# The block transposes of a triangular inversion, moved from VectorE to TensorE and ScalarE

**Profile.** How to read it: one execution, slowest core, us unless ns; L and a number is a source line. 1 busy time by engine, 2 the same in 40 slices (tenths; PEclk the granted TensorE clock), 3 DMA queues, 4 the chain that set the end, 5 groups by cost and what they waited for, 6 DMA issues and landing times.

```text
span 589.4 us, 11310 instructions
## 1 busy us (share of the span) xinstructions
PE 562.9 (96%) x4579; PEld 431.1 (73%) x4579; DVE 259.9 (44%) x622; ACT 192.8 (33%) x409; POOL 183.1 (31%) x126
## 2 busy tenths in 40 slices
PE   8999999999999999999999999989999999978894
PEld 7988887999999888666789997556566656644541
DVE  6698543782258333765421174223223323221126
ACT  6655455622124523356444312111111211110113
POOL 3443434273567534333552101111211111210021
PEclk9999999999999999999999999999999999999998
DMA  8866543422220310016989588999999999999986
GB/s 333 350 206 175 165 149 87 140 73 74 72 61 15 97 52 33 2 33 275 402 251 392 215 332 312 410 425 426 425 424 428 422 427 423 425 425 426 415 331 233
DMA packets 32083, 152.67 MB, mean 259 GB/s; under 512 B 8759, under 2 KB 12511, under 8 KB 25376
## 3 DMA queue, kind: packets, MB, share of 16 engines
q1 hardware_dynamic: 27360, 143.77, 63.2%
q0 software_dynamic: 4528, 8.15, 3.7%
q10 hardware_dynamic: 144, 0.03, 0.0%
HBM read 143.78 MB, written 16.27 MB: 272 GB/s over the span
## 4 chain that ended last, share of the span: by engine, by line
PE 76%; DMA 14%; DVE 4%; issue 2%; ACT 1%; POOL 1%; SPq 0%; DVEq 0%; POOLq 0%; ACTq 0%
PE bank L792 33%; PE bank L839 8%; DMA w<-in_expert_w_dram 8%; PE bank L1226 7%; DMA xg<-h2d,tok 6%; PE bank L1185 5%; PE bank L1200 5%; PE bank L817 2%; PE bank L1124 2%; PE bank L1138 2%; PE bank L1118 1%; PE bank L1238 1%; PE bank L1094 1%; PE bank L943 1%; PE bank L1010 1%
## 5 line engine op out<-in xcount | busy, mean ns | idle before, releaser
L1555 POOL TENSOR_TENSOR wlo<-raw,whi 128x1024 fp32r<-128x1024 f32 (+1 forms) x24 | 59.2, 2467 | 79.4 <-ACT whi L1255 75.3
L1682 POOL DMA_INDIRECT yd<-oy,dst x15 | 15.2, 1011 | 163.2 <-DVE oy L2217 152.5
L1200 PE MATMUL bank<-w,xT 128*64 128x256 f32 x512 | 58.1, 380 | 4.0 <-DMA w<-in_expert_w_dram 4.0
L1226 PE MATMUL bank<-w,hidT 128*64 128x512 f32 x256 | 58.5, 598 | 1.4 <-ACT hidT L1532 1.4
L1185 PE MATMUL bank<-w,xT 128*64 128x256 f32 x512 | 58.1, 380 | 1.7 <-issue 1.7
L792 PE MATMUL bank<-wlo,hHi 128*128 128x256 f32 (+2 forms) x192 | 55.9, 291 | 0.0
L1185 PEld LDWEIGHTS bank<-w,xT 128*64 128x64 f32 x512 | 36.9, 137 | 26.0 <-issue 10.1
L1200 PEld LDWEIGHTS bank<-w,xT 128*64 128x64 f32 x512 | 36.5, 137 | 22.9 <-DMA w<-in_expert_w_dram 4.9
L2195 DVE SCALAR_TENSOR_TENSOR hid<-bank,slot,sa 128x256 f32<-128x256 f32 x16 | 10.8, 673 | 93.1 <-issue 90.6
L792 PE MATMUL bank<-whi,hHi 128*128 128x256 f32 (+1 forms) x176 | 50.4, 287 | 0.0
L792 PE MATMUL bank<-whi,hLo 128*128 128x256 f32 (+1 forms) x176 | 49.6, 282 | 0.0
(11 more groups left out here) (385 smaller groups left out, 1146.3 us busy)
## 6 DMA issues: line engine op xcount, KB each, us to landing
w<-in_expert_w_dram SPq DMA_DIRECT2D x43, 2048.0 KB, 20.3
raw<-in_w_in_dram SPq DMA_DIRECT2D x24, 512.0 KB, 4.0
w<-in_expert_w_dram SPq DMA_DIRECT2D x10, 1024.0 KB, 7.8
yd<-zt SPq DMA_DIRECT2D x8, 512.0 KB, 5.1
yt<-yd SPq DMA_DIRECT2D x4, 1024.0 KB, 8.1
raw<-in_w_in_dram SPq DMA_DIRECT2D x6, 520.0 KB, 5.5
xt<-in_turned_dram SPq DMA_DIRECT2D x4, 512.0 KB, 6.8
X<-in_x_dram SPq DMA_DIRECT2D x4, 512.0 KB, 10.4
```

What stands on the lines that cost most here:

```text
L1200: m = pe.matmul(pb[7][r, 0:FF], xT[:, c, r], w3[u % 4][:, e, c * FF:(c + 1) * FF], start=(c == 0), stop=(c == KC - 1), skip_group_check=True)
L1226: m = pe.matmul(pb[5 + n][r, :], hidT[:, c, r], w2[s][:, n, (2 * e + c) * 512:(2 * e + c + 1) * 512], start=(c == 0), stop=(c == 1), skip_ ...
L1555: pool.tensor_tensor(low_of(g), raw_of(g), high_of(g).bitcast(F32), ALU.subtract).then_inc(wlo_done, 1)
L1682: pool.indirect_dma_start(yd.ap()[:, :], bass.IndirectOffsetOnAxis(ap=dst_i[o][:, 0:1].bitcast(U32), axis=0), oy[o][:, :], None, bounds_ch ...
```

**Timings so far.**

| | us |
|---|---|
| median of 3 runs | 593.03 (591.3 to 593.56) |
| profiled execution | 591.3, span in the trace 589.4 |
| TensorE matmuls busy | 562.9 (96%) |
| VectorE / ScalarE / GpSimd busy | 259.9 (44%) / 192.8 (33%) / 183.1 (31%) |
| chain that ended last, by engine | PE 76%, DMA 14%, DVE 4%, issue 2% |

**Reference program.**

```python
def gated_delta_rule(q, k, v, g, beta):
    C = GDN_CHUNK                      # 64; SEQ = 512, GDN_HEADS = 4, GDN_HEAD_DIM = 128
    ...
    decay = jnp.where(incl, jnp.exp(jnp.where(incl, diff, 0.0)), 0.0)
    kb = kc * bc
    lower = jnp.where(strict, jnp.einsum("bhnid,bhnjd->bhnij", kb, kc) * decay, 0.0)
    a_mat = lower + jnp.eye(C, dtype=F32)
    rhs = jnp.concatenate([vc * bc, kb * jnp.exp(gc)[..., None]], axis=-1)
    sol = lax.linalg.triangular_solve(a_mat, rhs, left_side=True, lower=True, unit_diagonal=True)
    u0, w = sol[..., :dv], sol[..., dv:]
    ...
```

**Change tried.** The initial `Xc` is no longer made by VectorE's transpose of `Uc`, but by TensorE (a matmul of `Uc` with the identity `id64`, task `xt`) and a ScalarE copy out of PSUM. In levels 1 to 4 `Uc` is no longer VectorE's transpose of the `Xc` of the level before; TensorE turns `Xc` by matmuls with `id64` (`UT`, after Y and before Xp), and ScalarE copies it out. Level 5 had such a `UT` already and keeps it. Behind granules 18 and 25 ScalarE splits its next weight after the `xt` copies instead of before. The semaphore `gate_exp` is split in two.

```diff
--- before.py
+++ after.py
@@ -96,10 +96,12 @@
 AFTER[15] += [("ssT", 0), ("dec", 0), ("dec", 1)]
 AFTER[16] += [("ss", 1), ("kt", 0), ("kt", 1), ("ssT", 1), ("kt", 2), ("ktv", 0), ("ktv", 1), ("ktv", 2), ("decx", 0)]
 AFTER[17] += [("kt", 3), ("ktv", 3), ("prep", 0)]
+AFTER[18].append(("xt", 0))
 for _i in range(LEVELS):
     AFTER[18 + _i].append(("lv", 0, _i))
 AFTER[23] += [("dec", 2), ("dec", 3), ("decx", 2)]
 AFTER[24] += [("fin", 0), ("prep", 2)]
+AFTER[25].append(("xt", 1))
 for _i in range(LEVELS - 1):
     AFTER[25 + _i].append(("lv", 1, _i))
 AFTER[26].append(("silu",))
@@ -142,10 +144,12 @@
                 b.append(task)
             elif task[0] == "prep":
                 b += [(n, task[1] + i) for n in ("KK", "QK") for i in range(2)]
+            elif task[0] == "xt":
+                b += [("XT", 2 * task[1]), ("XT", 2 * task[1] + 1)]
             elif task[0] == "lv":
                 _, pr, lv = task
                 b += [("Y", 2 * pr, lv), ("Y", 2 * pr + 1, lv)]
-                if lv == LEVELS - 1:
+                if lv:
                     b += [("UT", 2 * pr, lv), ("UT", 2 * pr + 1, lv)]
                 b += [("Xp" if lv < LEVELS - 1 else "Up", 2 * pr + i, lv) for i in range(2)]
             elif task[0] == "fin":
@@ -414,10 +418,10 @@
         ssx_done = sem("ssx_done"); first_low = sem("first_low"); xlo_done = sem("xlo_done"); tok_scaled = sem("tok_scaled"); ssx_dve = sem("ssx_dve"); hhi_done = sem("hhi_done")
         act_self = sem("act_self"); dve_self = sem("dve_self"); pool_self = sem("pool_self")
         tap0_done = sem("tap0_done"); silu_done = sem("silu_done")
-        z_in = sem("z_in"); gate_exp = sem("gate_exp"); gates_done = sem("gates_done")
+        z_in = sem("z_in"); gexp_in = sem("gexp_in"); gexp_done = sem("gexp_done"); gates_done = sem("gates_done")
         cum_done = sem("cum_done"); rows_done = sem("rows_done"); cexp_done = sem("cexp_done")
         vb_done = sem("vb_done"); s_bw = sem("s_bw"); s_cB = sem("s_cB"); s_gB = [sem(f"s_gB{t}") for t in range(T)]; xe_done = sem("xe_done")
-        um_low = sem("um_low"); u_turned = sem("u_turned"); sq_done = sem("sq_done"); root_done = sem("root_done"); ss_read = sem("ss_read"); kt_done = sem("kt_done")
+        um_low = sem("um_low"); sq_done = sem("sq_done"); root_done = sem("root_done"); ss_read = sem("ss_read"); kt_done = sem("kt_done")
         d_raw = sem("d_raw"); d_exp = sem("d_exp"); og_done = sem("og_done"); or_done = sem("or_done"); ds_ready = sem("ds_ready")
         di_ready = sem("di_ready"); qg_ready = sem("qg_ready")
         uinit = sem("uinit")
@@ -876,19 +880,20 @@
                         for t in (k[1], k[1] + 1):
                             tk = slice(t * P, (t + 1) * P)
                             four((what, t), lambda h, o: mm(o, kT[:, h, tk], right[:, h, tk]))
+                elif k[0] == "xt":
+                    for t in (2 * k[1], 2 * k[1] + 1):
+                        pe.wait_ge(uinit, t + 1)
+                        blocks(("XT", t), lambda h, r, o: mm(o, Uc[t % 2][r, h, :], id64[r, :]))
                 elif k[0] == "lv":
                     _, pr, lv = k
                     for i in range(2):
                         t = 2 * pr + i
-                        if lv:
-                            wait_read(pe, ("Xp", t, lv - 1))
-                        else:
-                            pe.wait_ge(uinit, t + 1)
+                        wait_read(pe, ("Xp", t, lv - 1) if lv else ("XT", t))
                         if lv < LEVELS - 1:
                             blocks(("Y", t, lv), lambda h, r, o: mm(o, Nm[i][r, h, r], Xc[i][r, h, :]))
                         else:
                             blocks(("Y", t, lv), lambda h, r, o: mm(o, Nm[i][UP, h, DN], Xc[i][UP, h, :]), (DN,))
-                    if lv == LEVELS - 1:
+                    if lv:
 
                         for i in range(2):
                             blocks(("UT", 2 * pr + i, lv), lambda h, r, o: mm(o, Xc[i][r, h, :], id64[r, :]))
@@ -898,7 +903,7 @@
                         if lv == LEVELS - 1:
                             pe.wait_ge(um_low, t + 1)
                         elif lv:
-                            pe.wait_ge(u_turned, 2 * (LEVELS - 2) * pr + 2 * (lv - 1) + i + 1)
+                            wait_read(pe, ("UT", t, lv))
                         if lv < LEVELS - 1:
                             blocks(("Xp", t, lv), lambda h, r, o: mm(o, Uc[i][r, h, :], Yc[i][r, h, :]))
                         else:
@@ -1359,10 +1364,10 @@
                 if k[0] == "evac":
                     evac(k[1])
                 elif k[0] == "gates":
-                    act.wait_ge(gate_exp, 1)
+                    act.wait_ge(gexp_in, 1)
                     act.activation(e8, az, ACT.Exp, scale=-1.0)
                     act.activation(eb.rearrange("p (t n) -> p t n", t=T), GAB[:, :, 4:8], ACT.Exp, scale=-1.0)
-                    act.activation(ea, PAL[:, :], ACT.Exp).then_inc(gate_exp, 1)
+                    act.activation(ea, PAL[:, :], ACT.Exp).then_inc(gexp_done, 1)
                 elif k[0] == "gcum":
                     act.wait_ge(cum_done, 2)
                     act.activation(egc, cum[:, 0:16], ACT.Exp)
@@ -1379,11 +1384,21 @@
                         act.activation(Dm[t % 2][:, :, :], Dm[t % 2][:, :, :], ACT.Exp).then_inc(d_exp, 1)
                     if k[1] == 0:
                         decay_rows(0)
+                elif k[0] == "xt":
+                    for t in (2 * k[1], 2 * k[1] + 1):
+                        name = ("XT", t)
+                        wait_full(act, name)
+                        release(act.activation(Xc[t % 2], vb4(name), ACT.Copy), name)
                 elif k[0] == "silu":
 
                     act.wait_ge(z_in, 3)
                     act.activation(mix[:, :, 256:D], mix[:, :, 256:D], ACT.Silu).then_inc(silu2_done, 1)
                     act.activation(PDT[0:1, 0:1], eps[0:1, :], ACT.Exp)
+                elif k[0] == "lv" and 0 < k[2] < LEVELS - 1:
+                    for i in range(2):
+                        name = ("UT", 2 * k[1] + i, k[2])
+                        wait_full(act, name)
+                        release(act.activation(Uc[i], vb4(name), ACT.Copy), name)
                 elif k[0] == "fin":
                     for t in (2 * k[1], 2 * k[1] + 1):
                         for name, dst, sc in ((("wT", t), kbg, -1.0), (("u0", t), vb, 1.0)):
@@ -1398,7 +1413,7 @@
 
             for g in range(GR_IN):
                 plain = g % 2 and GROUPS[g // 2][1] not in CONVN
-                behind = [k for k in AFTER[g] if k == ("fin", 0)]
+                behind = [k for k in AFTER[g] if k[0] == "xt" or k == ("fin", 0)]
                 if g > 1 and g // 2 != GIDX["q1"] and not plain and not behind and (g % 2 or GROUPS[g // 2 - 1][1] not in CONVN):
                     weight_high(act, g + 2)
                 for k in AFTER[g]:
@@ -1786,8 +1801,8 @@
                 dve.tensor_tensor(z8[:, :, 0:4], GAB[:, :, 0:4], dtv, ALU.add)
                 link(dve.tensor_tensor(hv[:, :, 4:8], FFT, fbv, ALU.add))
                 link(dve.tensor_scalar(z8[:, :, 4:8], hv[:, :, 4:8], -1.0, None, ALU.mult))
-                dve.scalar_tensor_tensor(out=az, in0=z8, scalar=-1.0, in1=z8, op0=ALU.mult, op1=ALU.max).then_inc(gate_exp, 1)
-                dve.wait_ge(gate_exp, 2)
+                dve.scalar_tensor_tensor(out=az, in0=z8, scalar=-1.0, in1=z8, op0=ALU.mult, op1=ALU.max).then_inc(gexp_in, 1)
+                dve.wait_ge(gexp_done, 1)
 
                 link(dve.tensor_scalar(dd, e8, 2.0, None, ALU.add))
                 link(dve.reciprocal(sv, dd))
@@ -1886,10 +1901,7 @@
                         j = dve.tensor_tensor(Yc[i][DN, :, :], Nm[i][DN, :, DN], half(const("nM1"), DN), ALU.mult)
                     link(j)
                     for i in range(2):
-                        j = dve.tensor_tensor(Uc[i], Yc[i], id64.unsqueeze(1).broadcast_to([P, NH, HB]), ALU.add)
-                    link(j)
-                    for i in range(2):
-                        dve.transpose(Xc[i], Uc[i]).then_inc(uinit, 1)
+                        dve.tensor_tensor(Uc[i], Yc[i], id64.unsqueeze(1).broadcast_to([P, NH, HB]), ALU.add).then_inc(uinit, 1)
                     for i, t in enumerate(tiles):
                         dve.wait_ge(di_ready, t + 1)
                         wait_full(dve, ("QK", t))
@@ -1907,9 +1919,6 @@
                                 name = (op, 2 * pr + i, lv)
                                 wait_full(dve, name)
                                 release(dve.tensor_tensor(out[i], vb4(name), in1[i], ALU.mult if op == "Y" else ALU.add), name)
-                        for i in range(2 if lv < LEVELS - 2 else 0):
-                            wait_read(dve, ("Xp", 2 * pr + i, lv))
-                            dve.transpose(Uc[i], Xc[i]).then_inc(u_turned, 1)
                     else:
                         for i in range(2):
                             name = ("Y", 2 * pr + i, lv)
```

**After the run.** Slower: a run takes 1.8% more time than it did.

The changed kernel takes 602.52 us (602.05 to 602.74), against 592.26 us of the kernel before in the same comparison: slower by 10.3 us, as the medians of four executions each have it. Over all 15 executions of the changed kernel, which took 602.05 to 605.15 us, the ratio is 1.0183, interval 1.0165 to 1.0202, which is 9.8 to 12.0 us.

What follows compares the result with a forecast made beforehand. The prediction took TensorE, busy 98.7 of 100 us, as the bound: 11.5 us of added matmul groups, minus 0.5 for the covered wait, plus 0.3 for chance waits, made +11.3 us, so 604.3 us, range 602.2 to 606.8.

Steps and rivals of the forecast that it cites:

- TensorE is the bound: From 130 to 230 us TensorE is busy 98.7 of 100 us at full clock, its matmuls almost the whole chain of waits.
- There is no hole in a level for more matmuls: In each level of the block inversion, Y and Xp follow so closely that no more matmuls could hide between them.
- The removed transposes return nothing: 20 VectorE transposes, 7.6 us, run during TensorE's next granule, none ending on the chain; removing them gives back no time.
- The price of a group, 1.15 us: Each added 32-record matmul group, 8 in levels 1 to 4 and 2 XT, costs 1.15 us like Xp; 11.5 us together.
- The pause for VectorE's read of Y, 0.06 us: Between Y and Xp, VectorE's read costs TensorE some 0.06 us, as tile 2 is computed while tile 1 is read.
- 0.5 had been allowed: In the 8 levels the added groups cover the small wait for Y, saving 0.5 us at most.
- Waits for ScalarE, 0.3 us: ScalarE's 20 PSUM copies, about 0.4 us each, are mostly covered by tile 2's matmuls; 0.3 us added for chance waits.
- Later stages swallow nothing: Stages after the mixer start later by the whole +11.3 us, since their loads are released by the mixer's progress.
- The other outcome named: Expert stage, DMA 94% busy after 300 us, is set by unmoved weight loads and swallows the delay: 593 us; same, chance 0.03.

**Why the prediction came near, and where its terms were off.**

The main cause, as measured: the 10 added groups of 32 TensorE records (each 64x64 float32 matmul is two records) stand in a stretch in which TensorE is busy 99% of the time, and each takes 0.94 us there; a pause of 0.29 us in eight of the levels hides 2.3 us of them. The same matmuls alone, with VectorE's transposes kept and no copy of the results, lengthen the stretch of the levels from 100.74 to 107.97 us, 7.2 of the 10.2 us that the change costs. The other 3.0 us are TensorE's waits for ScalarE's copies out of PSUM. Nothing comes back from VectorE.

**TensorE is the bound: right. There is no hole in a level for more matmuls: not quite.** A busy share of 99% counts the time in which a group's last matmul drains, and so hid a pause that is taken up below. Granules and levels alternate on TensorE. The granules stayed at 5.7 to 6.0 us in both kernels, and every level got longer: 2.29 to 3.22 us in levels 1 to 4 (3.38 in two of them), 2.29 to 3.45 in level 0. Undoing only the first turned matrix of each pair gave 599.82 us, undoing only levels 1 to 4 gave 594.10 us. The stretches of these two, 7.9 and 2.4 us over that before, add up to the whole, 10.2.

**The removed transposes return nothing: right.** The 20 transposes of about 420 ns, 7.6 us of VectorE's busy time as two of them overlap, ran while TensorE was in a granule, and none is on the chain of waits of the kernel before. The kernel that adds the matmuls and keeps all transposes has no wait for VectorE in its levels 1 to 3, and its levels are shorter than those of the changed kernel, 2.94 against 3.22 us. The Trainium skill says, in "VectorE: DVE Perf Modes", section "Rules for kernel authors", that the VectorE transpose is the fastest for a transpose of 32x32 within a bank. The runs agree as far as this kernel goes: the two transposes of a level take 0.76 us beside TensorE's path, and the other way takes 0.94 us on it, with two copies beside.

**The price of a group, 1.15 us: too high by a fifth.** This is the mis-sized term. The prediction took the duration of a merged row, from the first matmul's start to the last one's end. But a matmul lasts 220 ns and the next starts long before it ends, so the row holds a drain that the following group overlaps. In the changed kernel the next group's weight loads start 0.92 us after those of the first, with the matmuls alone 0.93 us, and with the UT groups computed twice a level grew from 3.22 to 4.16 us, 0.94 per group. So 10 groups are 9.4 us and not 11.5. That is 29 ns per record on average. The starts are not even: in the Y and UT groups of level 1 they come 6 to 7 and 51 to 52 ns apart in turn, in its Xp group 22 to 23 and 36. The Trainium skill ("TensorE: Matmul & The Clock Gate", section "Back-to-back issue gap") puts the gap of isolated matmuls of 1 to 64 columns at an issue floor of about 25 ns, and says that in a stream of weight loads and matmuls both set the spacing; an estimate by the 25 ns is 32 x 25 = 0.8 us for a group. The trace is near it on average and not from one record to the next.

**The pause for VectorE's read of Y, 0.06 us: too low.** It is 0.27 to 0.29 us in a level, for the same reason: the merged row's drain hid it on the chain. With the matmuls alone a level grew by 2.94 - 2.29 = 0.65 us, 0.29 less than the group's 0.94. From start to start of the weight loads, Y to Xp took 1.20 us in the kernel before and a group without a wait takes 0.93, a pause of 0.27. So the added matmuls did find some cover, 8 x 0.29 = 2.3 us where 0.5 had been allowed.

**Waits for ScalarE, 0.3 us: too low by far.** A copy lasts 0.38 us, and it was argued that the first tile's would be done while the second tile's matmuls run. But only the matmuls' issue hides it, 0.94 us a group, and not the row's 1.15: in level 1 of pair 0 the weight loads of UT, from 139.47 us, are through at about 140.4 (139.47 + 0.94), the first copy runs from 140.21 to about 140.6, and Xp's loads begin at 140.66. So the pause comes back: 3.22 - 2.94 = 0.28 us in six levels, 0.44 us in levels 2 and 4 of pair 1, and 3.45 - 3.22 = 0.23 us in each level 0. That is 1.7 + 0.9 + 0.5 = 3.1 us by level and 3.0 us over the stretch. What makes levels 2 and 4 of pair 1 longer is ScalarE's queue, as in the rows below for level 2, its timeline in the changed kernel: the evacuation of fqT and the weight split stand ahead of the copies, which begin at 216.97 us, 1.84 us after the start of Y at 215.13. In level 4 the evacuation is that of fkT and the copies begin at 234.99. In level 1 of pair 0 they begin 1.66 us after it (138.55 to 140.21), and in level 2 of pair 0, where ScalarE had been idle for 0.42 us, 1.67 us after it (147.66 to 149.33). So in the other levels the split of 1.06 us ahead of the copies costs nothing: the first turned tile is not full any sooner. With every UT group computed twice the pause moved to Xp's second tile and was 0.29 us. Whether UT ahead of Y would cover the copies was not tried.

```profile
215.23 0.60 ACT L1331 ACTIVATE fqT<-bank 128x512 f32<-128x512 f32 x1 [0.40 <-PE bank L796]
216.00 1.06 ACT L1260 ACTIVATE whi_tight<-raw 128x1024 fp32r<-128x1024 f32 x1 [0.17 <-ACT fqT L1331]
216.97 0.67 ACT L1401 ACTIVATE Xm<-bank 128x256 f32<-128x256 f32 x2
```

The three errors nearly cancel: the forecast was 11.5 - 0.5 + 0.3 = 11.3 us, the runs give 9.4 - 2.3 + 3.1 = 10.2 us. That the sum came so near is luck, as the terms were off by 2.1, 1.8 and 2.8 us. Of the 1.8 us between the forecast 604.3 and the measured 602.52, 0.8 come from the kernel before, which took 593.03 us first and 592.26 in the comparison. The measured time is only 0.3 us above the lower end of the stated range, 602.2.

**Later stages swallow nothing: right.** The other outcome named, that the expert stage is set by weight loads that do not move and the time stays at 593 us, did not come. What follows the levels took 359.3 us before and 360.2 after. In the kernels of the experiments it took 358.5 to 361.1 us, so a difference of 0.8 us is not to be read as an effect of the change. What releases the expert weights was not tested.

**What to carry to other kernels.**

Where the matmul engine is the bound, as here, a transpose that runs beside its path on an engine with time to spare is better left there, also if it takes 7.6 us in all; ask what its removal would let start earlier. Price a group of small pipelined matmuls by the distance from its start to the start of the group that follows it without a wait, and not by the length of the merged row: here 0.94 against 1.15 us. Each new handoff through PSUM to another engine wants its own line in the sum: matmuls that fill one engine's pause open a pause for the next one's copy, 0.28 us a level here, 0.44 us where that engine has an evacuation and a weight split ahead of the copy.

**What the runs showed of the hardware.**

- 64x64 float32 matmuls with weight loads take about 29 ns per record on average (0.93 to 0.94 us for 32), at granted clock 1.00, although each record lasts about 220 ns. They start in pairs, 6 to 7 ns apart within a pair and 51 to 52 ns to the next, or 22 to 23 and 36 ns apart in turn in the group behind the wait for ScalarE.
- Doubling the matmuls ahead of a copy did not cover the copy: the pause stayed at 0.29 us and moved from the first of two tiles to the second.
- A chain of waits made of merged rows can hide a pause as long as the drain of the last matmul: it showed 0.06 us between Y's read and Xp where filling the pause saved 0.29 us.
- A ScalarE copy of 128x256 float32 from PSUM to SBUF takes 0.38 us, VectorE's 32x32 block transpose of the same size in SBUF 0.42 us: the copy that goes with TensorE's transpose is by itself almost as long as the transpose that it replaces.
